# Spreading the next head's projections unevenly over the units of the attention loop

### Which function is being tuned?

```python
proj = _rmsnorm(h, g_mix) @ w_in            # -> u, q, k, v
logits = (jnp.einsum('bqhmd,bkhmd->bhmqk', q, k2).astype(f32) * ATT_SCALE + bias)
logits = jnp.where(mask, logits, NEG_INF)
a = jax.nn.softmax(logits, axis=-1)
wts = a[:, :, 0] - lam * a[:, :, 1]
o = jnp.einsum('bhqk,bkhe->bqhe', wts, v)
o = _rmsnorm(o, g_subln, SUBLN_EPS) * (1.0 - lambda_init)
```

### What was edited?

The weight of a unit, which says how much filler stands ahead of its weighted sum, was the same for all. Now it is 2.5 for the first unit of each pair of query tiles and for the first sample unit (`NU - 5`), and 1 for the others. As pieces are whole, some units get none.

```diff
     total = sum(f[1] for f in fill) or 1
+
+    share = [1.0 if u[0] != "p" or u[2] else 2.5 for u in UNITS]
+    share[NU - 5] = 2.5
     out, done, at = [("S", h, 0)], 0, 0
     for k in range(NU):
...
-        while at < len(fill) and (done < total * (k + 1) / (NU - 1) or k == NU - 1):
+        while at < len(fill) and (done < total * sum(share[:k + 1]) / sum(share[:NU - 1]) or k == NU - 1):
             out.append(fill[at][0])
```

### What did one profiled run look like?

The page is one execution under the profiler, slowest core; times in us unless marked ns, Lnnn a source line. Parts: engine busy times, 40 slices in busy tenths (PEclk is TensorE's granted clock), DMA queues, the critical chain, the costliest instruction groups (busy, mean ns, idle before and its releaser), DMA issues.

```text
span 2182.1 us, 38057 instructions; the slowest of 8 cores (2154.9 to 2182.1 us)
## 1 busy us (share of the span) xinstructions
PE 1894.9 (87%) x14835; PEld 1160.8 (53%) x15016; DVE 776.7 (36%) x1522; ACT 482.0 (22%) x764; POOL 192.2 (9%) x242
## 2 busy tenths in 40 slices
PE   1468589889889889688879999999999999999995
PEld 1334267567567567467745544545454454545442
DVE  2733322432432442422341243241523414143348
ACT  2722233444444443400230000000000000000004
POOL 0010110221221110010000000000000000000000
PEclk9998799999999999789979999999999999999998
DMA  6764563663663661889045435434452544345204
GB/s 162 236 60 41 50 82 47 73 70 47 73 69 49 71 74 32 205 121 131 1 78 78 59 58 78 78 55 62 78 75 48 73 78 71 47 78 78 39 1 174
DMA packets 278198, 167.77 MB, mean 77 GB/s; under 512 B 137905, under 2 KB 266929, under 8 KB 273144
## 3 DMA queue, kind: packets, MB, share of 16 engines
q0 software_dynamic: 248368, 114.06, 42.1%
q1 hardware_dynamic: 29656, 51.26, 7.6%
HBM read 257.89 MB, written 21.45 MB: 128 GB/s over the span
## 4 chain that ended last, share of the span: by engine, by line
PE 78%; DVE 9%; issue 5%; DMA 4%; ACT 2%; DVEq 1%; another core or an unknown queue 0%; SPq 0%; ACTq 0%; POOLq 0%
PE score L692 16%; PE score L695 16%; PE bank L711 14%; PE bank L511 7%; PE bank L594 3%; PE bank L662 3%; PE score L662 2%; PE bank L485 2%; PE bank L495 2%; DMA xs<-xin 2%; PE score L557 2%; PE score L426 2%; PE bank L426 2%; PE bank L621 2%; DVE hres L1193 1%
## 5 line engine op out<-in xcount | busy, mean ns | idle before, releaser
L692 PE MATMUL score<-n2T,wgu 128*128 128x512 bf16 (+1 forms) x2078 | 363.7, 326 | 5.0 <-issue 1.9
L695 PE MATMUL score<-n2T,wgu 128*128 128x512 bf16 (+1 forms) x2068 | 362.3, 325 | 2.3
L711 PE MATMUL bank<-wd,actT 128*128 128x512 bf16 x1551 | 342.5, 379 | 12.8 <-DVE hres L1193 7.3
L1193 DVE TENSOR_TENSOR hres<-bank,hres 128x512 f32<-128x512 f32 x396 | 271.3, 691 | 69.8 <-PE bank L711 69.0
L1169 DVE TENSOR_TENSOR actT<-score,sgt 128x512 bf16<-128x512 f32 x132 | 73.7, 558 | 622.0 <-ACT sgt L887 622.0
L692 PEld LDWEIGHTS score<-n2T,wgu 128*128 128x128 bf16 x2112 | 178.8, 98 | 176.3 <-issue 5.5
L695 PEld LDWEIGHTS score<-n2T,wgu 128*128 128x128 bf16 x2112 | 178.8, 98 | 166.2
L887 ACT ACTIVATE sgt<-score 128x512 f32<-128x512 f32 x132 | 64.7, 490 | 903.1 <-PE score L695 903.1
L711 PEld LDWEIGHTS bank<-wd,actT 128*128 128x128 bf16 x1584 | 153.8, 98 | 198.4 <-issue 14.9
L833 ACT ACTIVATE pt<-score,cols 128x1024 bf16<-128x1024 f32 x128 | 141.6, 1113 | 211.2 <-PE score L557 104.0
L511 PEld LDWEIGHTS bank<-w,xO 128*128 128x128 bf16 x2048 | 118.3, 98 | 13.2 <-issue 3.5
(11 more groups left out here) (222 smaller groups left out, 1767.0 us busy)
## 6 DMA issues: line engine op xcount, KB each, us to landing
wgu<-w_gate POOLq DMA_DIRECT2D x22, 1024.0 KB, 9.5
wgu<-w_up POOLq DMA_DIRECT2D x22, 1024.0 KB, 13.6
wd<-w_down POOLq DMA_DIRECT2D x11, 2048.0 KB, 12.8
xs<-xin SPq DMA_DIRECT2D x17, 1024.0 KB, 9.0
w<-w_in POOLq DMA_DIRECT2D x32, 512.0 KB, 7.9
y<-hres SPq DMA_DIRECT2D x9, 1024.0 KB, 3.9
ktm<-ck POOLq DMA_DIRECT2D x16, 512.0 KB, 6.8
vc<-cv POOLq DMA_DIRECT2D x16, 512.0 KB, 10.9
```

What stands on the lines that cost most here:

```text
L692: mm = pe.matmul(bkf(bA)[:, 0:n], lhsT=wgu[pair % 2][:, c, 0, sub * 128:(sub + 1) * 128], rhs=n2T[:, c, c0:c0 + n], start=(c == 0), stop=( ...
L695: mm = pe.matmul(bkf(bB)[:, 0:n], lhsT=wgu[pair % 2][:, c, 1, sub * 128:(sub + 1) * 128], rhs=n2T[:, c, c0:c0 + n], start=(c == 0), stop=( ...
L711: mm = pe.matmul(bkf(b), lhsT=actT[g % 2][:, i, tt * 128:(tt + 1) * 128], rhs=wd[g % 2][:, i, cb * 512:(cb + 1) * 512], start=(i == 0), st ...
L1193: dve.tensor_tensor(out=hv, in0=bkf(b), in1=hv, op=ALU.add).then_inc(free[b], 1)
```

### How fast was the old version?

| | us |
|---|---|
| median of 3 runs (range) | 2181.66 (2178.46 to 2494.9) |
| profiled execution, its own time | 2183.14 |
| its span on the slowest core | 2182.1 |
| span, other cores | 2154.9 to 2181.4 |
| TensorE matmul busy | 1894.9 (87%) |
| VectorE busy | 776.7 (36%) |
| ScalarE busy | 482.0 (22%) |

### What happened to the run time?

Run time went down by 1.4%.

| | before | after |
|---|---|---|
| median us (range) | 2182.22 (2178.46 to 2494.9, 4 runs) | 2152.14 (2150.49 to 2153.11, 4 runs) |
| profiled execution, its own time | 2183.14 | 2152.16 |
| its span on the slowest core | 2182.1 | 2151.1 |
| attention, first scores to output projection, mean of 8 cores | 632.9 | 602.4 |
| output projection, mean of 8 cores | 139.6 | 137.2 |

The ratio is 0.9862, 95% interval 0.9845 to 0.9879: 1.4% faster, within 2%. The gain lies in the attention. In some executions of any of these kernels one die runs at a lower clock (the 2494.9 us above is one), and ratios and all that follows leave those executions and dies out. Further kernels have L594 to L601 for it.

What follows compares the result with a forecast made beforehand. The prediction took TensorE to bound the attention, with its waits as what can be won: 2181.7 - 21 (bank waits) + 4 (new waits) - 1 (head 7) = about 2164 us, range 2152 to 2180.

Steps and rivals of the forecast that it cites:

- The wait is on the path and is what the change takes: Attention, heads 0 to 6: TensorE's waits for VectorE to empty banks 4 and 5, 23 us together, set the end.
- Minus 21 us for it: Pair starts, seven heads with projections: about 3 of 3.3 us of bank waits go per head, minus 21 us.
- Plus 4 us of new waits: Attention: bunched second-cache transposes and less filler before each head's last weighted sum cost plus 4 us together.
- second cache's bunched transposes: Each head: three transposes now stand in a row and wait on VectorE's copies, put at 0.5 us.
- the output transposes: Each head: their 0.8 us wait shrinks in return for the bunched transposes.
- The 0.3 us for the last weighted sum of each head: End of each head: one piece less ahead of the last weighted sum, perhaps 0.3 us more.
- Head 7, minus 1 us: Head 7, without projections: its 11.0 us of bank waits lose at most one 0.5 us transpose, twice.
- Each piece covers the 3.5 us: Starts of pairs 1 to 3: filler of 3.8, 2.9 and over 4 us covers VectorE's 3.5 us chains nearly or wholly.
- The stated way to be slower: Attention: transposes wait 2.6 us, lean units open 1 us ScalarE waits; some 30 us lost against 21 won, about 2190 us.

Runs made afterwards that it cites:

- the kernel with the new waits mended: Kernel before, heads 0 to 6: four pieces moved ahead, kf group 0's second half before pair 2's end, transposes into pair 1; 2163.24 us, ratio 0.9909.

### Why was the prediction right in kind and too small?

The main cause of the 30 us: before, TensorE waited at the start of each pair of query tiles for VectorE to empty two PSUM banks. With more filler ahead of that weighted sum the wait fell from 24.8 to 1.0 us in heads 0 to 6 of one core, and the attention stage from 632.9 to 602.4 us. It holds only because the last filler that VectorE must copy out ends ahead of the pair's end. With that one piece (the second half of kf group 0) put back behind it, the kernel took 2180.10 us.

- **The wait is on the path and is what the change takes: right.** With VectorE's sums of squares put behind the emptying of both banks and the placement left as before, the stage was 11.8 us shorter. On the changed placement the same step gave 3.9 us. At the same granted clock a head went from 79.5 to 76.4 us, and its idle time from 8.4 to 5.2.
- **Minus 21 us for it: near.** It was 23.8 on one core. The head measured for the forecast was a middle one; head 0 had 4.5 us of this wait instead of 3.3, and all of it went.
- **Plus 4 us of new waits: wrong in sign.** The second cache's bunched transposes did cost 0.5 us per head as estimated (17.1 to 20.4 us in all), but the output transposes, now apart from them, lost their whole wait of 0.8 us (5.0 us in all). The 0.3 us for the last weighted sum of each head did not come: one head of seven showed 0.4 us. Together with the small ones the other waits of heads 0 to 6 went down by 1.3 us.
- **Head 7, minus 1 us: near in waits, short in time.** Its listed waits fell by 1.2 us. With the even placement put back there alone, the stage was 2.0 us longer on cores 0 to 3, most of it TensorE's clock (granted 0.80 instead of 0.83).
- **No term for the clock: missing, and the largest error on the slow cores.** On the core measured above, TensorE's idle time fell by 25.2 us and its busy time by 3.0, and the stage by 28.2. The metric is the slowest core. On core 7, one of the two slowest before, the stage went from 635.4 to 603.1 us: 25.3 of the 32.3 us are idle time, and 7.0 are the same matmuls done faster (549.9 to 542.9 us busy), TensorE running at 2.4 instead of 1.2 GHz for longer.
- **"Each piece covers the 3.5 us" was incomplete reasoning that came out right, and that was luck.** It counted how much filler stands there, and not what frees the filler's own bank. With four pieces moved to the starts of the pairs and nothing else, the wait for banks 4 and 5 fell by 22.6 us as the forecast would have it, and the kernel did not gain (0.9988, 0.9958 to 1.0018). 12.7 us of waiting for the KT copy and 5.8 us for exponentials had come in, and TensorE's busy time in the attention had grown by 8.4 us, by a lower clock. VectorE works its list in order: the copy of a bank filled by 585.1 us began at 586.70, after both chains. That agrees with the Trainium skill, "PSUM — Partial Sum Buffer", section "Engine vs sequencer instructions", which calls VectorE's queue strictly first in, first out.
- **The stated way to be slower (lean units open waits for ScalarE)** did not happen with the change, but it did in the kernel with four moved pieces alone: 5.8 us of such waits in heads 0 to 6, 1.0 us the longest, in pair 1, whose second and third units held too little filler.

In short: 21 became 24, plus 4 became minus 1, and the clock, 3.0 us on one core and 7.0 on one of the slowest, was not counted. The mechanism was right; the measured 2152.14 us is 12 us under the forecast of 2164 and lies at the very edge of the range of 2152 to 2180. That it is still inside is luck.

### What carries over to other kernels?

Filler covers a wait only if what it needs itself is not queued behind the thing waited for. Where one in-order engine empties both the result banks and the filler banks, end the last piece that it must copy out ahead of the long chain, and put behind it pieces whose banks are already free or that another engine empties. When a placement gives no gain, compare the list of waits line by line, and TensorE's busy time too, before dropping the theory. Here 22.6 us of one wait went, 18.5 us of two others came, and 8.4 us of lower clock made up for the rest and more.

### What did the runs show of the hardware that was not expected?

A wait of 2 to 3 us can cost more than itself: sometimes TensorE then runs at 1.2 GHz for a while, sometimes it does not. The same wait for the third transpose of a cache, core 1, first before (one head), then after (another):

```profile
543.98 0.16 PE L533 MATMUL bank<-ident_b,ktm 16*128 16x16 bf16 x1 [2.94 <-DVE kcT L1095]
544.57 1.89 PE L485 MATMUL bank<-xO,w 128*128 128x512 bf16 x8 [0.43 <-DVE kcT L1095]
```

```profile
461.64 0.16 PE L536 MATMUL bank<-ident_b,ktm 16*128 16x16 bf16 x1 [2.56 <-DVE kcT L1098]
462.24 5.30 PE L488 MATMUL bank<-xO,w 128*128 128x512 bf16 x16 [0.43 <-DVE kcT L1098]
```

After 2.94 us of idling eight matmuls took 1.89 us, full clock; after 2.56 us sixteen took 5.30 us where 3.62 is full clock. A wait of 1.11 us for banks 4 and 5 before the change and one of 1.41 us at pair 3, in the kernel with the new waits mended, were followed by full clock (0.61 us for eight matmuls). But a short wait is no guarantee. Before the change, on core 3, two waits of 0.81 and 0.89 us stood close together, and the sixteen matmuls behind them took 1.87 us, where core 1 shows 1.05:

```profile
477.94 0.66 PE L540 MATMUL bank<-ident_b,ob 128*128 128x128 bf16 x9 [0.81 <-DVE kcT L1095]
479.49 1.87 PE L488 MATMUL bank<-xHS,w 128*128 128x128 bf16 x16 [0.89 <-DVE abT L1067]
```

No run here shows what decides it. The clock is no small term: with VectorE's sums of squares put last on the placement of before, TensorE idled 18.9 us less on one core and was busy 7.7 us longer. The Trainium skill, "TensorE: Matmul & The Clock Gate", section "What's actually happening", has the throttled state as the default and activity as what releases it; the two levels (5.30 us is partly the lower one, and 3.47 us for eight such matmuls wholly) agree with these rows.

A chain of small VectorE operations costs its hand-overs too: before the change, at the end of pair 0, 3.46 us passed from the first reciprocal (722.02) to the end of the second bank's addition (725.48), of which the operations themselves are 2.5.
